# The low-part score matmuls contract over 64 rows instead of 128, and one low-part load per head goes

## The chip, the cores and the metric

One NeuronCore of a Trainium2 chip runs the kernel. Its engines are TensorE (PE, with its weight loads in a row of their own, PEld), VectorE (DVE), ScalarE (ACT), GpSimd (POOL) and SyncE (SP), which here only issues DMAs. The metric is the time of one launch on the device, in microseconds (us); less is better.

## The reference

A trunk of two layers on x of 1 x 1024 x 1024 in float32. Layer 0 is grouped-query attention over a band of two 64-wide chunks, with rotary positions and a learned sink per head ("swa": 16 query heads, 4 key/value heads). Layer 1 is causal softmax attention with a bias from a running sum of log forget gates ("fox": 16 heads). Each is followed by a SwiGLU block of width 2816. Cut to the two places that matter:

```python
# swa: HEAD_DIM = 64
logits = jnp.einsum('bcqhgd,bckhd->bchgqk', q, kb, preferred_element_type=jnp.float32) * (HEAD_DIM ** -0.5)
logits = jnp.where(valid[None, :, None, None, None, :], logits, NEG_INF)
probs = jax.nn.softmax(jnp.concatenate([logits, sink], axis=-1), axis=-1)[..., :-1]
o = jnp.einsum('bchgqk,bckhd->bcqhgd', probs.astype(vb.dtype), vb)

# fox: one block of 128 queries
s = jnp.einsum('bqhd,bkhd->bhqk', qb, k, preferred_element_type=jnp.float32) * scale
s = s + cb[..., None] - cum_k[:, :, None, :]
s = jnp.where((k_pos[None, :] <= q_pos[:, None])[None, None], s, NEG_INF)
p = jax.nn.softmax(s, axis=-1)
return jnp.einsum('bhqk,bkhd->bqhd', p.astype(v.dtype), v)
```

## The kernel before

Every float32 operand of a matmul is split into a high part (what the matmul format keeps) and a low part (the rest), and a product is the sum of several matmuls into one PSUM tile. In the projections and the SwiGLU blocks these are three (high x high, low x high, high x low; `chunk`, L1327 to L1329), each with 128 contracted rows. They fill most of the run.

A score contracts over the head dimension, 64, while the array has 128 rows. The kernel puts the two parts one above the other. In fox, the tile `key` holds the high part of K in its rows 0 to 63 and the low part in its rows 64 to 127. `q_hi` holds the high part of Q twice, in either half, so that one matmul over 128 rows gives q_hi times (k_hi + k_lo). `q_lo` holds the low part of Q twice as well, so that the second matmul gives q_lo times (k_hi + k_lo). In swa the roles are swapped: `swa_q` has the high part of Q above its low part, `swa_k_hi` and `swa_k_lo` have a part of K twice. A third matmul in bfloat16, `ident_bf` times a mask, adds the causal or band mask (fox: on the diagonal piece alone).

The two attentions are loops over units (fox: 16 heads; swa: 4 groups of four query heads). Each unit has steps over tiles of 128 queries: six steps in fox (with `tiles` (0, 1), (2, 3), 4, 5, 6, 7), eight in swa. Fox cuts its scores in pieces of at most 512 keys, 12 pieces to a head, so 192 low-part matmuls of L1423 in the program; swa has four to a step, 128 of L1435 in all. In a step

- PE turns the probabilities of step s (`transposes`, L1455), issues the scores of a later step (`qk`, four ahead in fox, three in swa; L1422, L1423, L1426 and L1434, L1435, L1437), and multiplies with V for a group already split (`pv`, L1473, L1474 and L1479 to L1481);
- DVE takes the scores out of PSUM with their row minimum of the negated score (L1000, L1006), splits off low parts (`fox_p_lo` L1039, `swa_p_lo` L1042, `o_lo` L1051 and L1056) and, in fox, adds the two halves of the result (`joint` L1067);
- ACT does the exponentials (L677, L684), the high parts (L700, L703, L712, L717) and, in fox, moves the upper half of the result down (`v_low_part` L726);
- POOL divides by the row sums (L561, L567).

Each engine works off its instructions in the order in which they are written. Semaphores hold it where it needs another engine: `pv` of fox waits for `joint` of the group before (`fox_joined`), since there is one PSUM bank for results.

SP issues the loads. The parts of Q and K of each head come from DRAM scratch tensors that ACT's queue filled, through `load_qk`: in fox six transfers of 64 rows by 1024 (256 KB each), then the gate sums `cum_all` (512 KB, broadcast) and two of V; in swa, two of Q (1024 KB each), four of K and four of V. The second buffer of a head shares its memory with the projection's inputs, so unit 1 of either attention can be loaded only when the last projection is done and stored. `qk` waits at step 0 of a unit until all the unit's Q and K transfers have landed, by a count: `qk_dmas` of them.

Of the kernel before, what the change touches and what calls it, by code (L numbers as in the profile page):

```python
# [6 lines left out]
FP32 = mybir.dt.float32  # L7
# [7 lines left out]
P = 128  # L15
# [5 lines left out]
HD = 64  # L21
# [14 lines left out]
def trunk(nc, x, norm_mix, norm_ffn, swa_w_in, swa_sinks, swa_w_out, fox_w_in, fox_f_bias, fox_w_out,  # L36
# [5 lines left out]
    with ctx:  # L42
        base = (nc.sbuf_base + 63) // 64 * 64

        def at(name, kib, shape, dt=FP32):
            return nc.alloc_sbuf_tensor_at(name, shape, dt, offset=base + int(kib * 1024))
# [28 lines left out]
        swa_q = [at("swa_q0", 16, [P, GQ, SEQ], F32R), at("swa_q1", 64, [P, GQ, SEQ], F32R)]  # L75
        swa_k_hi = [at("swa_k_hi0", 152, [P, SEQ], F32R), at("swa_k_hi1", 80, [P, SEQ], F32R)]
        swa_k_lo = [at("swa_k_lo0", 156, [P, SEQ], F32R), at("swa_k_lo1", 84, [P, SEQ], F32R)]
# [74 lines left out]
        def sem(name):  # L152
            return ctx.enter_context(nc.semaphore(name))
# [71 lines left out]
        def wait(eng, s, value):  # L225

            if not (isinstance(value, int) and value <= 0):
                eng.wait_ge(s, value)
# [14 lines left out]
        def half(h):  # L243
            return slice(h * HALF, (h + 1) * HALF)
# [11 lines left out]
        class Attention:  # L256
            def __init__(self, name):
                self.fox = name == "fox"
                self.units = FOX_H if self.fox else SWA_KV
                self.qk, self.v = (fox_qk, fox_v) if self.fox else (swa_qk, swa_v)  # L260
                self.qk_dmas, self.v_dmas = (6, 2) if self.fox else (6, 4)

                self.qk_in = [sem(f"{name}_qk_in{e}") for e in range(2)]
                self.v_in = [sem(f"{name}_v_in{e}") for e in range(2)]
                self.qk_done = sem(f"{name}_qk_done")
                self.max_done = sem(f"{name}_max_done")
                self.exp_done = sem(f"{name}_exp_done")
                self.sum_done = sem(f"{name}_sum_done")
                self.inv_done = sem(f"{name}_inv_done")
                self.norm_done = sem(f"{name}_norm_done")  # L270
                self.t_done = sem(f"{name}_t_done")
                self.ph_done = sem(f"{name}_ph_done")
                self.t_free = sem(f"{name}_t_free")
                self.pv_done = sem(f"{name}_pv_done")
                self.oh_done = sem(f"{name}_oh_done")
                self.o_free = sem(f"{name}_o_free")

                self.tiles = [(0, 1), (2, 3), (4,), (5,), (6,), (7,)] if self.fox else [(t,) for t in range(TT)]
                self.steps = len(self.tiles)
                self.rings = 6 if self.fox else 4  # L280

                self.ahead = dict(qk=4, scores=4, exps=3, inverse=3, norm=3) if self.fox else \
                    dict(qk=3, scores=3, exps=2, inverse=1, norm=1)


                self.blocks = [[[(0, 0, 1), (1, 0, 2)]], [[(2, 0, 3)], [(3, 0, 4)]]] + \
                    [[[(t, 0, 4)], [(t, 4, t - 3)]] for t in range(4, TT)] if self.fox else [[1]] + [[0, 1]] * (TT - 1)
                self.fills = [len(b) for b in self.blocks]
                self.unit_fills = sum(self.fills)
                self.groups = TT // 2 if self.fox else TT  # L290

                n = 2 * self.unit_fills
                self.turns = [T_BANKS[i % 3] for i in range(n)]
                if n % 3 == 1:
                    self.turns[-1] = T_BANKS[1]
# [59 lines left out]
        def rows(e):  # L355
            return slice(e * HD, (e + 1) * HD)

        def fox_w(t):
            return (t + 1) * P

        def fox_at(t):

            return {1: P, 3: HALF}.get(t, 0)
# [10 lines left out]
        def fox_operands(u, e):  # L374

            if isinstance(u, int) and u == 0:
                return fox_first
            return [b[e] for b in (fox_q_hi, fox_q_lo, fox_k, fox_values)]
# [12 lines left out]
        def _(sp):  # L391
# [12 lines left out]
            def load_qk(a, u, e):  # L404
                hi, lo = a.qk

                wait(sp, a.qk_done, a.steps * (u - 1))
                if a.fox:
                    q_hi, q_lo, k = fox_operands(u, e)[:3]
                    for r in range(2):  # L410
                        sp.dma_start(q_hi[rows(r), :].bitcast(FP32), hi[bass.ds(u * HD, HD), :]).then_inc(a.qk_in[e], 16)
                        sp.dma_start(k[rows(r), :].bitcast(FP32), a.qk[r][bass.ds((FOX_H + u) * HD, HD), :])\
                            .then_inc(a.qk_in[e], 16)
                        sp.dma_start(q_lo[rows(r), :].bitcast(FP32), lo[bass.ds(u * HD, HD), :]).then_inc(a.qk_in[e], 16)

                    wait(sp, a.max_done, a.steps * (u - 1))
                    sp.dma_start(cum_all[e][:, :], cum_scr[bass.ds(u, 1), :].to_broadcast([P, SEQ])).then_inc(cum_in[e], 16)
                    return
                load_q(a, u, e)
                load_k(a, u, e)  # L420

            def load_q(a, u, e):
                for r in range(2):
                    sp.dma_start(swa_q[e][rows(r), :, :].bitcast(FP32),
                                 a.qk[r][2 * u * P:(2 * u + 2) * P, :].rearrange("(g p) n -> p g n", p=HD))\
                        .then_inc(a.qk_in[e], 16)

            def load_k(a, u, e):
                at0 = slice((SWA_Q + u) * HD, (SWA_Q + u + 1) * HD)
                for r in range(2):  # L430
                    sp.dma_start(swa_k_hi[e][rows(r), :].bitcast(FP32), a.qk[0][at0, :]).then_inc(a.qk_in[e], 16)
                    sp.dma_start(swa_k_lo[e][rows(r), :].bitcast(FP32), a.qk[1][at0, :]).then_inc(a.qk_in[e], 16)

            def load_v(a, u, e, pi):

# [878 lines left out]
        def _(pe):  # L1314
            T = nc.tensor
# [90 lines left out]
            def qk(a, u, e, s):  # L1406
                n = a.count(u, s)
                at0 = s % 2 * SEQ

                wait(pe, a.max_done if a.fox else a.exp_done, n - 1)  # L1410
                if s == 0:

                    pe.wait_ge(a.qk_in[e], 8 * a.qk_dmas * (u - e + 2))
                if a.fox:
                    q_hi, q_lo, key = fox_operands(u, e)[:3]
                    for t in a.tiles[s]:
                        qs, w = slice(t * P, (t + 1) * P), fox_w(t)
                        for cc in range(0, w, HALF):
                            ww = min(HALF, w - cc)
                            ps = psum[:, at0 + fox_at(t) + cc:at0 + fox_at(t) + cc + ww]  # L1420
                            diagonal = cc + ww == w
                            T.matmul(ps, q_hi[:, qs], key[:, cc:cc + ww], start=True, stop=False)  # L1422
                            last = T.matmul(ps, q_lo[:, qs], key[:, cc:cc + ww], start=False,  # L1423
                                            stop=not diagonal)
                            if diagonal:
                                last = T.matmul(ps[:, ww - P:ww], ident_bf[:, :], causal_bf[:, :], start=False,  # L1426
                                                stop=True)
                else:
                    qs = slice(s * P, (s + 1) * P)
                    k0 = (s - 1) * P if s else 0  # L1430
                    w0 = 0 if s else P
                    for g in range(GQ):
                        ps = bank[s % 2 * 2 + g % 2][:, g // 2 * 2 * P + w0:(g // 2 + 1) * 2 * P]
                        T.matmul(ps, swa_q[e][:, g, qs], swa_k_hi[e][:, k0:(s + 1) * P], start=True, stop=False)  # L1434
                        T.matmul(ps, swa_q[e][:, g, qs], swa_k_lo[e][:, k0:(s + 1) * P], start=False,  # L1435
                                 stop=False)
                        last = T.matmul(ps, ident_bf[:, :], band_bf[:, w0:2 * P], start=False, stop=True)  # L1437
                last.then_inc(a.qk_done, 1)
# [121 lines left out]
            for t in range(TT):  # L1560
# [4 lines left out]
                for k in range(KD):  # L1565
                    at0 = t % 2 * D + k * P
                    last = T.transpose(psum[:, at0:at0 + P], start_x[t % 4][:, k * P:(k + 1) * P], ident[:, :])
# [18 lines left out]
            for h in range(2):  # L1586
                for k in range(KD):
# [3 lines left out]
                    last = T.matmul(dst, wf_lo[:, k, :], h_hi[:, k, half(h)], start=False, stop=k == KD - 1)  # L1591
# [9 lines left out]
            for t in range(TT):  # L1601
# [5 lines left out]
                for k in range(KD):  # L1607
                    last = T.transpose(out_bank(t)[:, k * P:(k + 1) * P], x_fin[:, k, t * P:(t + 1) * P], ident[:, :])
# [43 lines left out]
```

## Time and profile before

| | |
|---|---|
| median of 3 runs | 2532.71 us (2529.8 to 2533.84) |
| the profiled execution, its own time | 2529.8 us |
| its span | 2527.8 us |
| PE busy | 2426.9 us (96%) |
| DVE busy | 1201.2 us (48%) |
| ACT busy | 803.5 us (32%) |
| POOL busy | 346.0 us (14%) |
| granted TensorE clock, mean | 0.988 |

Busy shares are means over the whole span. The projections and SwiGLU blocks keep PE alone busy, while in the swa attention (about 208 to 335 us from the start of the span) and the fox attention (about 1437 to 1690 us) four engines share the work. The end of a matmul is modelled in the trace, so the distance from one start to the next says more about its cost than its duration does: a 128x512 matmul has a duration of 0.39 us, and the next one starts 0.23 us after it.

### The profile page before, as it was taken

The numbers are of one execution on the slowest core, as the hardware profiler recorded it, in microseconds if no ns is written. First come the engines' busy times: TensorE is split into PE (matmuls) and PEld (weight loads), VectorE is DVE, ScalarE is ACT, GpSimd is POOL, SyncE is SP. The second block draws the span as 40 slices with busy tenths as digits, with TensorE's granted clock in tenths as the row PEclk, the third lists the DMA queues.
The fourth block names the chain that finished last, engine by engine and source line by source line (L and its number), as shares of the span: only waits on it lengthen the run. The fifth ranks groups of instructions, "written<-read, shape, count | busy, mean of one in ns | idle before, by whom it ended". The sixth has DMA issues, their size and how long they took to land.

```text
span 2527.8 us, 33472 instructions
## 1 busy us (share of the span) xinstructions
PE 2426.9 (96%) x11716; PEld 2012.1 (80%) x11716; DVE 1201.2 (48%) x1932; ACT 803.5 (32%) x1576; POOL 346.0 (14%) x247
## 2 busy tenths in 40 slices
PE   4998999999999999999999899999999999999998
PEld 3776778888888888887888788878888888888887
DVE  7797954333233323344533499974333223323332
ACT  3116953211012112233222289973222112111223
POOL 3232422000000000021000156642000000000012
PEclk8999999999999999999999999999999999999999
DMA  5258431111111111122443677742111111111112
GB/s 187 84 174 202 91 101 50 42 50 50 50 50 42 51 49 50 47 89 82 151 149 125 192 180 174 173 127 74 43 50 50 50 41 50 46 54 50 42 47 79
DMA packets 277137, 220.44 MB, mean 87 GB/s; under 512 B 63297, under 2 KB 252097, under 8 KB 275921
## 3 DMA queue, kind: packets, MB, share of 16 engines
q1 hardware_dynamic: 259168, 171.07, 25.4%
q10 hardware_dynamic: 17904, 48.53, 5.3%
q8 instruction: 38, 0.62, 0.1%
q14 instruction: 27, 0.21, 0.0%
HBM read 169.18 MB, written 50.40 MB: 87 GB/s over the span
## 4 chain that ended last, share of the span: by engine, by line
PE 84%; DVE 9%; ACT 3%; issue 2%; ACTq 1%; POOL 1%; DMA 0%; SPq 0%; DVEq 0%
PE psum L1327 25%; PE psum L1328 25%; PE psum L1329 25%; PE psum L1455 2%; DVE work_b L1219 2%; PE psum L1473 2%; PE psum L1474 1%; PE psum L1422 1%; PE psum L1423 1%; DVE neg_max L1006 1%; DVE swa_p_lo L1042 1%; DVE o_lo L1056 1%; DVE start_h L1185 1%; DVE ssq L1195 1%; POOL score L567 1%
## 5 line engine op out<-in xcount | busy, mean ns | idle before, releaser
L1327 PE MATMUL psum<-h_hi,w_hi 128*128 128x512 f32 x1984 | 778.3, 392 | 14.4 <-DVE w_lo L936 14.4
L1329 PE MATMUL psum<-h_hi,w_lo 128*128 128x512 f32 x1984 | 774.0, 390 | 0.0
L1328 PE MATMUL psum<-h_lo,w_hi 128*128 128x512 f32 x1984 | 774.0, 390 | 0.0
L1327 PEld LDWEIGHTS psum<-h_hi,w_hi 128*128 128x128 f32 x1984 | 373.9, 188 | 96.3 <-issue 17.5
L1328 PEld LDWEIGHTS psum<-h_lo,w_hi 128*128 128x128 f32 x1984 | 374.0, 188 | 78.0 <-issue 1.0
L1329 PEld LDWEIGHTS psum<-h_hi,w_lo 128*128 128x128 f32 x1984 | 373.6, 188 | 78.2
L630 ACT ACTIVATE w_hi<-w_raw 128x1024 fp32r<-128x1024 f32 x188 | 197.3, 1049 | 449.9 <-PE psum L1329 444.6
L936 DVE TENSOR_TENSOR w_lo<-w_raw,w_hi 128x1024 fp32r<-128x1024 f32 x188 | 239.3, 1273 | 133.7 <-ACT w_hi L630 128.0
L1327 PE MATMUL psum<-hid_hi,w_hi 128*128 128x512 f32 x704 | 273.9, 389 | 0.0
L1328 PE MATMUL psum<-hid_lo,w_hi 128*128 128x512 f32 x704 | 273.9, 389 | 0.0
L1329 PE MATMUL psum<-hid_hi,w_lo 128*128 128x512 f32 x704 | 273.9, 389 | 0.0
L1111 DVE TENSOR_TENSOR x_t<-psum,x_t 128x512 f32 (+1 forms) x128 | 88.4, 691 | 373.7 <-PE psum L1329 365.2
L561 POOL TENSOR_TENSOR score<-score,inv_l 128x128 f32<-128x128 f32 (+7 forms) x128 | 155.2, 1223 | 375.5 <-DVE inv_l L1023 375.4
L965 DVE TENSOR_TENSOR work_a<-psum,rstd 128x512 f32<-128x512 f32 x108 | 74.3, 691 | 262.2 <-PE psum L1329 232.4
L965 DVE TENSOR_TENSOR work_b<-psum,rstd 128x512 f32<-128x512 f32 x88 | 60.6, 691 | 278.2 <-PE psum L1329 278.2
L797 ACT ACTIVATE hid_hi<-work_b 128x512 f32 (+1 forms) x88 | 54.3, 632 | 427.8 <-DVE work_b L1153 427.8
L594 POOL COPY ssq<-sq 128x512 f32<-128x512 f32 x8 | 5.6, 704 | 1343.4 <-ACT sq L771 1343.4
L791 ACT ACTIVATE work_a<-work_a 128x512 f32<-128x512 f32 x88 | 55.4, 632 | 318.2 <-DVE work_a L965 318.2
L1328 PEld LDWEIGHTS psum<-hid_lo,w_hi 128*128 128x128 f32 x704 | 132.1, 188 | 27.5
L1327 PEld LDWEIGHTS psum<-hid_hi,w_hi 128*128 128x128 f32 x704 | 132.1, 188 | 27.4
L1329 PEld LDWEIGHTS psum<-hid_hi,w_lo 128*128 128x128 f32 x704 | 132.1, 188 | 27.4
L1455 PE MATMUL psum<-ident,score 128*128 128x128 f32 x816 | 117.0, 280 | 13.8 <-POOL score L567 8.8
(153 smaller groups left out, 3028.3 us busy)
## 6 DMA issues: line engine op xcount, KB each, us to landing
w_raw<-in_ffn_w_gate_up SPq DMA_DIRECT2D x88, 512.0 KB, 3.7
w_raw<-in_ffn_w_down SPq DMA_DIRECT2D x32, 448.0 KB, 3.7
w_raw<-in_fox_w_in SPq DMA_DIRECT2D x24, 512.0 KB, 4.0
x_t<-x_scr SPq DMA_DIRECT2D x8, 1024.0 KB, 6.9
w_raw<-in_ffn_w_down SPq DMA_DIRECT2D x16, 512.0 KB, 3.9
fox_qk_hi<-part_hi ACTq DMA_DIRECT2D x16, 512.0 KB, 2.6
fox_qk_lo<-part_lo ACTq DMA_DIRECT2D x16, 512.0 KB, 3.8
cum_all<-cum_scr SPq DMA_DIRECT2D x16, 512.0 KB, 7.7
```

The costliest lines, as they stand in the source:

```text
L561: last = nc.gpsimd.tensor_tensor(sc, sc, inv_l[sl][:, i:i + 1].to_broadcast([P, fox_w(t)]), ALU.mult)
L630: nc.scalar.activation(w_hi[p][:, :, :], w_raw[p][:, :, :], ACT.Copy).then_inc(w_high, 1)
L791: nc.scalar.activation(work_a[:, half(h)], work_a[:, half(h)], ACT.Silu)\
L797: nc.scalar.activation(hid_hi[:, bass.ds(j, 1), half(h)], work_b[:, half(h)].unsqueeze(1), ACT.Copy).then_inc(hid_hi_done, 1)
L936: V.tensor_tensor(w_lo[p][:, :, :], w_raw[p][:, :, :], w_hi[p][:, :, :].bitcast(FP32), ALU.subtract)\
L965: V.tensor_tensor(dst[:, half(h)], src, rstd[:, half(h)], ALU.mult).then_inc(evac_done, 1)
L1111: V.tensor_tensor(xs, bank[2 * p + h].unsqueeze(1), xs, ALU.add).then_inc(evac_done, 1)
L1219: last = V.tensor_copy(work_b[32 * b:32 * b + 32, :], work_a[32 * (b ^ 1):32 * (b ^ 1) + 32, :])
L1327: T.matmul(bank[2 * p + h], w_hi[p][:, k, :], mh[:, k, half(h)], start=k == 0, stop=False)
L1328: T.matmul(bank[2 * p + h], w_hi[p][:, k, :], ml[:, k, half(h)], start=False, stop=False)
L1329: last = T.matmul(bank[2 * p + h], w_lo[p][:, k, :], mh[:, k, half(h)], start=False, stop=k == n - 1)
L1455: last = T.transpose(tb[:, b * P:(b + 1) * P], score[sl][:, at0:at0 + P], ident[:, :])
```

## The change

The low-part score matmul of fox reads the rows 0 to 63 of `q_lo` and of `key`, and that of swa the rows 0 to 63 of `swa_q` and `swa_k_lo`; the product of the two low parts falls away. With it, `q_lo` and `swa_k_lo` are loaded into their rows 0 to 63 alone, and `qk_dmas` falls from six to five in both attentions.

```diff
-                self.qk_dmas, self.v_dmas = (6, 2) if self.fox else (6, 4)
+                self.qk_dmas, self.v_dmas = (5, 2) if self.fox else (5, 4)
...
                         sp.dma_start(k[rows(r), :].bitcast(FP32), a.qk[r][bass.ds((FOX_H + u) * HD, HD), :])\
                             .then_inc(a.qk_in[e], 16)
-                        sp.dma_start(q_lo[rows(r), :].bitcast(FP32), lo[bass.ds(u * HD, HD), :]).then_inc(a.qk_in[e], 16)
+                    sp.dma_start(q_lo[rows(0), :].bitcast(FP32), lo[bass.ds(u * HD, HD), :]).then_inc(a.qk_in[e], 16)
...
                 for r in range(2):
                     sp.dma_start(swa_k_hi[e][rows(r), :].bitcast(FP32), a.qk[0][at0, :]).then_inc(a.qk_in[e], 16)
-                    sp.dma_start(swa_k_lo[e][rows(r), :].bitcast(FP32), a.qk[1][at0, :]).then_inc(a.qk_in[e], 16)
+                sp.dma_start(swa_k_lo[e][rows(0), :].bitcast(FP32), a.qk[1][at0, :]).then_inc(a.qk_in[e], 16)
...
                             T.matmul(ps, q_hi[:, qs], key[:, cc:cc + ww], start=True, stop=False)
-                            last = T.matmul(ps, q_lo[:, qs], key[:, cc:cc + ww], start=False,
+                            last = T.matmul(ps, q_lo[rows(0), qs], key[rows(0), cc:cc + ww], start=False,
                                             stop=not diagonal)
...
                         T.matmul(ps, swa_q[e][:, g, qs], swa_k_hi[e][:, k0:(s + 1) * P], start=True, stop=False)
-                        T.matmul(ps, swa_q[e][:, g, qs], swa_k_lo[e][:, k0:(s + 1) * P], start=False,
+                        T.matmul(ps, swa_q[e][rows(0), g, qs], swa_k_lo[e][rows(0), k0:(s + 1) * P], start=False,
                                  stop=False)
```

The order of the instructions on PE, DVE, ACT and POOL is the same in both kernels; SP's is not. Before, SP issues this for fox's head 1 (`fox_q_hi_78`, `fox_q_lo_80` and `fox_k_82` are the second buffers, `cum_all_138` and `fox_values_68` its gate sums and V):

```order
L411 DMA fox_q_hi_78<-fox_qk_hi 64x1024
L412 DMA fox_k_82<-fox_qk_hi 64x1024
L414 DMA fox_q_lo_80<-fox_qk_lo 64x1024
L411 DMA fox_q_hi_78<-fox_qk_hi 64x1024
L412 DMA fox_k_82<-fox_qk_lo 64x1024
L414 DMA fox_q_lo_80<-fox_qk_lo 64x1024
L417 DMA cum_all_138<-cum_scr 128x1024
L440 DMA fox_values_68<-fox_v_hi 128x8x64
L440 DMA fox_values_68<-fox_v_lo 128x8x64
```

After the change SP issues for the same head:

```order
L411 DMA fox_q_hi_78<-fox_qk_hi 64x1024
L412 DMA fox_k_82<-fox_qk_hi 64x1024
L411 DMA fox_q_hi_78<-fox_qk_hi 64x1024
L412 DMA fox_k_82<-fox_qk_lo 64x1024
L414 DMA fox_q_lo_80<-fox_qk_lo 64x1024
L417 DMA cum_all_138<-cum_scr 128x1024
L440 DMA fox_values_68<-fox_v_hi 128x8x64
L440 DMA fox_values_68<-fox_v_lo 128x8x64
```

One of the two `q_lo` transfers is gone; the other is still the last of those that `qk` waits for, with five ahead of `cum_all` in place of six.

In swa, the loads of K for unit 1 (`swa_k_hi_90` and `swa_k_lo_92`), with what stands around them on SP, differ like this:

```order
 L424 DMA swa_q_88<-swa_qk_hi 64x4x1024
 L424 DMA swa_q_88<-swa_qk_lo 64x4x1024
-L431 DMA swa_k_hi_90<-swa_qk_hi 64x1024
-L432 DMA swa_k_lo_92<-swa_qk_lo 64x1024
-L431 DMA swa_k_hi_90<-swa_qk_hi 64x1024
+L431 DMA swa_k_hi_90<-swa_qk_hi 64x1024 x2
 L432 DMA swa_k_lo_92<-swa_qk_lo 64x1024
 L446 DMA v_hi_74<-swa_v_hi 128x8x64 x2
```

Here too one transfer of four falls away and the low part of K comes last.

## Rows read from the trace of the kernel before

**Rows 1.** The page: span, and busy time of each engine with its share.

```profile
span 2527.8 us, 33472 instructions
PE 2426.9 (96%) x11716; PEld 2012.1 (80%) x11716; DVE 1201.2 (48%) x1932; ACT 803.5 (32%) x1576; POOL 346.0 (14%) x247
```

**Rows 2.** Busy time by stretch: swa, then fox; engine busy (count), clock, DMA share, GB/s.

```profile
240.00:270.00 30.00, 28.04 (x189) 22.52 (x187) 28.19 (x67) 27.07 (x98) 13.47 (x8) 1.00 0.76 151
1437.00:1455.00 18.00, 9.84 (x63) 7.79 (x63) 11.44 (x32) 10.55 (x27) 7.11 (x7) 0.90 0.80 237
1520.00:1580.00 60.00, 55.79 (x425) 49.25 (x425) 58.28 (x164) 56.85 (x143) 38.38 (x32) 1.00 0.76 171
```

**Rows 3.** PE's groups, fox, 1460 to 1640 us: shape, count, busy, mean ns, idle before.

```profile
L1473 PE MATMUL psum<-fox_p_hi,fox_values 128*128 128x256 f32 x222 | 56.2, 288 | 11.4 <-DVE joint L1067 11.0
L1423 PE MATMUL psum<-fox_k,fox_q_lo 128*128 128x512 f32 (+1 forms) x142 | 47.2, 345 | 0.0
```

**Rows 4.** Chain that ended last, 1460 to 1640 us, by line.

```profile
by line: PE psum L1455 18.4%; PE psum L1473 15.9%; PE psum L1474 14.0%; issue 10.2%; PE psum L1423 9.8%; PE psum L1422 9.8%; ACT score L677 3.3%; ACT fox_p_hi L700 2.9%; ACT v_low_part L726 2.8%; DVE joint L1067 2.8%; PE psum L1426 2.3%; AC
```

**Rows 5.** The same chain within one head, 1500 to 1518 us: start, length, what.

```profile
1502.15 0.39 PE psum L1473
...
1504.16 0.18 PE psum L1423
...
1510.83 0.18 PE psum L1423
...
1513.15 0.13 PE psum L1474
...
1517.49 0.43 DVE joint L1067
...
1517.97 0.39 PE psum L1473
```

**Rows 6.** DVE's groups of fox with idle time before them, 1460 to 1640 us.

```profile
L1039 DVE TENSOR_TENSOR fox_p_lo<-psum,fox_p_hi 128x256 fp32r<-128x256 f32 (+1 forms) x142 | 72.7, 551 | 3.3 <-ACT fox_p_hi L700 1.3
L1067 DVE TENSOR_TENSOR joint<-psum,v_low_part 64x256 f32<-64x256 f32 x47 | 19.4, 412 | 0.9
```

**Rows 7.** Chain that ended last in swa, 260 to 275 us: two steps of DVE.

```profile
262.91 1.29 DVE swa_p_lo L1042 x2
264.20 1.14 DVE neg_max L1006
...
266.95 1.29 DVE swa_p_lo L1042 x2
```

**Rows 8.** PE's groups, swa, 240 to 330 us.

```profile
L1435 PE MATMUL psum<-swa_k_lo,swa_q 128*128 128x256 f32 (+1 forms) x89 | 24.8, 278 | 0.0
L1455 PE MATMUL psum<-ident,score 128*128 128x128 f32 x172 | 23.6, 279 | 5.2 <-POOL score L567 4.7
```

**Rows 9.** Timeline of PE where 128 weight columns turn into 16.

```profile
1178.80 0.39 PE L1328 MATMUL psum<-h_lo,w_hi 128*128 128x512 f32 x1
1179.03 0.39 PE L1329 MATMUL psum<-h_hi,w_lo 128*128 128x512 f32 x1
1179.25 0.40 PE L1589 MATMUL psum<-h_hi,wf_hi 128*16 128x512 f32 x1
1179.49 0.40 PE L1590 MATMUL psum<-h_lo,wf_hi 128*16 128x512 f32 x1
```

**Rows 10.** Timeline of the weight loads at the same place.

```profile
1178.80 0.19 PEld L1329 LDWEIGHTS psum<-h_hi,w_lo 128*128 128x128 f32 x1
1179.03 0.09 PEld L1589 LDWEIGHTS psum<-h_hi,wf_hi 128*16 128x16 f32 x1
```

**Rows 11.** Chain at fox's head 1, 1439 to 1456 us.

```profile
1447.27 0.60 SPq L412
...
1447.91 6.35 DMA fox_q_lo<-fox_qk_lo
```

**Rows 12.** Waits, 1448 to 1456 us: total, times, longest.

```profile
PE psum L1422 <- DMA fox_q_lo<-fox_qk_lo: 5.5, 1, 5.5
```

## The prediction

> **What bounds the kernel now.** I read the page first, for the spread of the work: PE is busy in 96% of a span of 2527.8 us, DVE in 48% [rows 1]. The change touches only the two attentions, so I then asked for the busy time of their stretches [rows 2]. A reader is to see that four engines are full there at once: of 60 us of fox, DVE is busy for 58.3, ACT for 56.9 and PE for 55.8, and of 30 us of swa DVE has 28.2, PE 28.0 and ACT 27.1. The share alone doesn't tell which of them sets the pace, so next comes the chain that ended last.
>
> In fox, from 1460 to 1640 us, most of the chain is PE's, and the low-part score matmul L1423 is 9.8% of it [rows 4]. These 180 us hold 142 of those matmuls [rows 3], 12 to a head, so 11.8 heads of 15.2 us each, and L1423's part of the chain is 0.098 x 180 / 11.8 = 1.49 us per head. One low-part matmul occupies PE for less than its modelled duration: the 128x512 ones start 0.23 us apart with a duration of 0.39 [rows 9], 0.16 too much; the mean of 0.345 [rows 3] is thus about 0.185 us, and twelve are 2.2 us. So 1.49 / 2.2, two thirds or **8 of the 12** low-part matmuls of a head, lie on the chain. The chain within one head shows it too [rows 5]: from 1502.15 to 1513.28 us PE works without a wait, through the low-part matmuls at 1504.16 to 1510.83 and others between, then ACT and DVE finish the last group of the head up to `joint` at 1517.49, and PE goes on at 1517.97. In that last part, PE issues the other four low-part matmuls off the chain and then waits: 11.4 us before L1473, 0.97 per head [rows 3], and 1.1 with the 0.16 of the modelled end.
>
> DVE is nearly as tight: its waits in the same 180 us are 3.3 + 0.9 us for these two groups [rows 6], and by the stretch of 60 us it is idle for at most 1.7 us, 0.43 us per head [rows 2]. Whatever PE would gain, fox can thus gain about 0.4 us per head; what PE loses on the eight, fox loses.
>
> In swa the chain runs through DVE: the same instruction L1042 stands there at 262.91 and 266.95, so a step is 4.04 us with DVE's work back to back [rows 7]. PE waits 5.2 us for POOL in 172 / 8 = 21.5 steps [rows 8], 0.24 us per step, and with the modelled end of the 128x512 matmul ahead of it 0.24 + 0.16 = **0.40 us of slack**. Four low-part matmuls lie in a step.
>
> **The change part by part.** *The matmuls.* None is removed: 192 of L1423 and 128 of L1435 stay, in the same order, with as many columns of weights and as many columns streamed; only the contracted rows go from 128 to 64. No row of this trace has a matmul over 64 rows. Let c be what one low-part matmul costs PE more than now, with the two changes of the used part of the array around it (128 to 64 rows and back). Then fox pays per head the larger of 8c and 12c - 1.1 us, in 16 heads, and swa 4c - 0.40 us per step where that is above zero, in 32 steps.
>
> The nearest rows for c are those where the used part of the array changes in columns: at 1179.03 us comes a matmul with 128 weight columns, at 1179.25 the first with 16. The distance is 0.22 us, against 0.23 between the two ahead of it and 0.24 behind [rows 9]. The weight load of the new shape still runs beside the matmul before it, at 1179.03 [rows 10]. This change costs nothing. From it I take c = 0 for the sum. The lower bound comes from PE's time for half of the rows: if it halved, c = -0.09 us; fox would then gain no more than DVE's 0.43 us per head, 16 x 0.43 = 6.9 us, and swa nothing, since DVE bounds it. The upper bound comes from everything that PE now hides at a change: the 0.16 us of a matmul's tail and the 0.19 us of a weight load [rows 9, 10], at two changes, c = 0.70 us. Fox: 12 x 0.70 - 1.1 = 7.3 us per head, 117 us; swa: 2.8 - 0.4 = 2.4 us per step, 77 us; together 194 us.
>
> The Trainium skill speaks against the change here. "TensorEngine Tiling (Array Packing)", section "Key Properties", says that a change of tiling mode, as opposed to a change of the tile within a mode, drains TensorE, and its list of modes has both the 64-row and the 32-column ones. The rows of this trace do not bear it out for columns, at 0.22 us against 0.23. By the rule the sum would be that of the first rival below.
>
> *The loads.* SP issues 16 transfers of 256 KB less in fox and 4 less in swa. One place is on a path, fox's head 1: PE waits 5.5 us for the last `q_lo` transfer [rows 12], which was issued at 1447.91 us, 0.64 after the one before [rows 11], and took 6.35 us to land. Now it is the fifth instead of the sixth. If the issue counts, it comes 0.64 us earlier; if the bytes do, 0.256 MB at 237 GB/s [rows 2] is 1.1 us. I take 0.9 us, once. In swa, from 240 to 330 us, no wait for a transfer shows on PE [rows 8], and in fox's steady part none either [rows 3]; DMA is busy for 76% there [rows 2], so a load more or less is covered by the 15.2 us of the head computed meanwhile. Were that cover gone, it would be a wait of about 1.1 us per head. What is late next at head 1 is the start of its own scores, since `cum_all` and V come behind `q_lo` as before, each moved forward by the same 0.6 to 1.1 us, and DVE's first read waits for `cum_all`.
>
> *DVE, ACT, POOL* have the same instructions. The product of the low parts that is left out was part of a matmul that remains, so nothing is saved there.
>
> **The sum.** Against the profiled execution's own 2529.8 us: 0 for the matmuls, -0.9 for the loads, 2528.9 us. The median of the runs shown is 2.9 us above that execution, so I forecast 2531.8 us. A measurement of this kernel can't tell 0.2%, 5 us, from no change; the forecast is well inside.
>
> **The rivals.** *The change of rows empties the array.* Results of a 64-row matmul could leave the array sooner than those of the 128-row one ahead of it, which writes to the same PSUM tile, so PE could let the first end before the second starts. For it speaks that rows and not columns set how long results travel, so the rows on columns needn't hold for it; against it, those same rows, the only ones with any change of shape. At the tail's 0.16 us per change c = 0.32 us: fox 12 x 0.32 - 1.1 = 2.7 us per head, 44 us; swa 1.28 - 0.40 = 0.88 us per step, 28 us; less 0.9: +71 us, 2603 us. At half of this tail c = 0.16 us: fox 1.28 x 16 = 20.5, swa 0.24 x 32 = 7.7, +27 us, 2560 us. It decides the sign from c = 0.05 us up, where fox's 8 x 0.05 x 16 = 6.4 us exceed the gain and the 5 us. Swa begins to pay at c = 0.10 us.
>
> *Half the rows, half the time.* If the low-part matmul takes PE half as long, fox goes to DVE's bound: -6.9 - 0.9 us, 2525 us. For it: 8 of 12 lie on the chain. Against it: two matmuls with 16 columns of weights in place of 128 keep their 0.23 us, so a smaller used part of the array is not faster [rows 9].
>
> *The loads are worth more.* If head 1's wait is a matter of crowded DMA engines, the missing transfer could bring all of 2 us; with the steady state covered this gives 2531 us, no other verdict than the forecast. That the change doesn't do what it says would show in the shape of L1423: 128 rows still, and then 2531.8 us too.
>
> **How the numbers follow.** Forecast, c within 0.03 us of nothing: 0.50. The array empties, c from 0.05 up: 0.43, of which 0.12 lie above c = 0.25, some 2590 us. Half the time: 0.07. Slower by over 0.2% is 0.43, within 0.50, faster 0.07. The forecast's own range is 2527 to 2537 us; since the slower case has almost as much chance, the range for 8 in 10 goes on to 2590.
>
> **What would show it.** In the profile after, L1423 and L1435 with 64 rows; the distance from a start of L1422 to that of L1423 and on to the next: 0.23 us for 512 columns if c = 0. If the array empties, these distances grow, the weight load of L1423 starts later than its neighbour's matmul, and PE's wait before L1473 shrinks from 0.97 us per head towards nothing, while DVE's and ACT's idle time grows. The wait for `fox_q_lo` at head 1 falls from 5.5 to about 4.6 us. The forecast is wrong if the fox stretch, 1437 to 1690 us, is more than 5 us longer.

## The result and the profile after

The changed kernel takes 2595.22 us in the median of 4 runs (2593.2 to 2597.19), the kernel before 2532.32 us (2529.8 to 2533.84): a ratio of **1.0251, with a 95% interval of 1.0236 to 1.0265**. It is slower by 63 us, and the forecast of 2531.8 us and its range up to 2590 us both missed. Of the prediction's rivals the first, a price at each change of rows, is what happened; that the price is the array running empty is shown below only in part. The rival had priced it at +27 us for a half and +71 us for a full tail per change.

The page of the changed kernel, first the span and the busy times that answer to [rows 1]:

```profile
span 2592.6 us, 33438 instructions
PE 2521.0 (97%) x11716; PEld 2036.8 (79%) x11716; DVE 1211.6 (47%) x1932; ACT 806.6 (31%) x1576; POOL 347.0 (13%) x247
```

PE has the same 11716 matmuls and is busy for 94 us more; the other engines have the work they had. Where it went is seen by stretch. These are the columns of [rows 2]: PE, PEld, DVE, ACT and POOL with their counts, the granted clock, the share of the DMA engines, GB/s. The first two rows are the start of swa, the third its steady part, then the start of fox and 60 us of its middle:

```profile
215.00:225.00 10.00, 6.88 (x22) 4.12 (x20) 2.72 (x8) 3.58 (x16) 2.90 (x2) 0.50 1.13 227
225.00:240.00 15.00, 15.00 (x66) 10.71 (x65) 9.77 (x24) 8.97 (x30) 3.79 (x2) 0.73 0.88 180
240.00:270.00 30.00, 30.00 (x161) 21.68 (x160) 24.64 (x56) 23.33 (x86) 12.29 (x7) 1.00 0.53 115
1464.00:1482.00 18.00, 14.27 (x64) 8.75 (x64) 11.66 (x32) 10.83 (x27) 7.16 (x7) 0.92 0.81 238
1550.00:1610.00 60.00, 59.24 (x365) 43.92 (x364) 50.40 (x140) 48.81 (x120) 32.42 (x26) 1.00 0.58 134
```

In both attentions PE is now the only full engine. DVE has fallen from 28.2 of 30 us to 24.6 and from 58.3 of 60 us to 50.4, and PE gets 365 matmuls done in 60 us of fox where it did 425. From the first to the last matmul on attention's tiles, swa takes 168.6 us where it took 140.2, and fox 300.6 where it took 262.9: +28.4 and +37.7 us. The rest of the program is as before.

The groups of PE and of DVE in fox, 1490 to 1670 us (10 heads; the last field is the idle time before the group and what ended it), answer to [rows 3] and [rows 6]:

```profile
L1423 PE MATMUL psum<-fox_k,fox_q_lo 64*128 64x512 f32 (+2 forms) x120 | 52.6, 438 | 0.0
L1422 PE MATMUL psum<-fox_k,fox_q_hi 128*128 128x512 f32 (+2 forms) x120 | 51.4, 429 | 0.0
L1473 PE MATMUL psum<-fox_p_hi,fox_values 128*128 128x256 f32 x192 | 48.4, 287 | 2.0 <-DVE joint L1067 1.5
L1039 DVE TENSOR_TENSOR fox_p_lo<-psum,fox_p_hi 128x512 fp32r<-128x512 f32 (+2 forms) x120 | 61.2, 550 | 5.3 <-ACT fox_p_hi L700 4.0
L1067 DVE TENSOR_TENSOR joint<-psum,v_low_part 64x256 f32<-64x256 f32 x40 | 16.7, 417 | 12.8 <-ACT v_low_part L726 11.8
```

The low-part matmul has 64 rows (`64*128`), as it should. PE's wait before L1473 has shrunk from 0.97 to 0.2 us per head, and DVE, which hardly waited, now waits 12.8 + 5.3 us in these 10 heads, for ACT, which in turn waits for PE. The chain of the same stretch has turned with it; L1423 alone is 21.4% of it, where it was 9.8% [rows 4]:

```profile
by line: PE psum L1423 21.4%; PE psum L1455 19.5%; PE psum L1422 15.5%; PE psum L1473 14.3%; PE psum L1474 13.3%; PE psum L1426 5.4%; issue 3.1%; DVE joint L1067 2.3%; ACT v_low_part L726 1.9%; DVE o_lo L1051 1.8%; DVE neg_max L1000 0.5%; D
```

The price of one change of rows can be read off a single step. Here are the scores of one tile of 640 keys in the timeline of the kernel before (start, length, what), with two pieces and a mask, and the weight loads of the same instructions:

```profile
1513.81 0.48 PE L1422 MATMUL psum<-fox_k,fox_q_hi 128*128 128x512 f32 x1
1514.12 0.39 PE L1423 MATMUL psum<-fox_k,fox_q_lo 128*128 128x512 f32 x1
1514.35 0.40 PE L1422 MATMUL psum<-fox_k,fox_q_hi 128*128 128x512 f32 x1
1514.59 0.39 PE L1423 MATMUL psum<-fox_k,fox_q_lo 128*128 128x512 f32 x1
1514.82 0.23 PE L1426 MATMUL psum<-causal_bf,ident_bf 128*128 128x128 bf16 x1
...
1513.89 0.19 PEld L1423 LDWEIGHTS psum<-fox_k,fox_q_lo 128*128 128x128 f32 x1
1514.12 0.19 PEld L1422 LDWEIGHTS psum<-fox_k,fox_q_hi 128*128 128x128 f32 x1
1514.36 0.19 PEld L1423 LDWEIGHTS psum<-fox_k,fox_q_lo 128*128 128x128 f32 x1
```

And the same step in the changed kernel:

```profile
1533.19 0.48 PE L1422 MATMUL psum<-fox_k,fox_q_hi 128*128 128x512 f32 x1
1533.60 0.50 PE L1423 MATMUL psum<-fox_k,fox_q_lo 64*128 64x512 f32 x1
1534.03 0.50 PE L1422 MATMUL psum<-fox_k,fox_q_hi 128*128 128x512 f32 x1
1534.46 0.50 PE L1423 MATMUL psum<-fox_k,fox_q_lo 64*128 64x512 f32 x1
1534.89 0.23 PE L1426 MATMUL psum<-causal_bf,ident_bf 128*128 128x128 bf16 x1
...
1533.60 0.18 PEld L1423 LDWEIGHTS psum<-fox_k,fox_q_lo 64*128 64x128 f32 x1 [0.25 <-issue]
1534.03 0.19 PEld L1422 LDWEIGHTS psum<-fox_k,fox_q_hi 128*128 128x128 f32 x1 [0.24 <-issue]
1534.46 0.18 PEld L1423 LDWEIGHTS psum<-fox_k,fox_q_lo 64*128 64x128 f32 x1 [0.24 <-issue]
```

The distance between starts is 0.43 us where it was 0.23. In the kernel before, the weight load of each float32 matmul starts while the one ahead of it runs (1513.89, 1514.12, 1514.36) and is done before it is needed. Now a weight load starts together with its own matmul (1533.60, 1534.03, 1534.46) and not earlier, after a quarter of a microsecond in which the weight path stood still. It happens in both directions, into the 64-row matmul and out of it. The start of a load alone doesn't prove a cost: the load of the bfloat16 mask starts with its own matmul in the kernel before too, at 1514.82, and yet the mask stands only 0.23 us behind the matmul ahead. The distance between starts is what counts. From the first start to that of the mask, the two pieces take 1.70 us, up from 1.01: 0.69 us for two low-part matmuls. It is less where the distance was long before: in swa, one group of high, low and mask takes 0.646 us from start to start, up from 0.360 (medians of the two traces), and of the 0.360 the step from high to low alone is 0.20. A group of the kernel before:

```profile
286.28 0.36 PE L1434 MATMUL psum<-swa_k_hi,swa_q 128*128 128x256 f32 x1
286.48 0.28 PE L1435 MATMUL psum<-swa_k_lo,swa_q 128*128 128x256 f32 x1
286.60 0.28 PE L1437 MATMUL psum<-band_bf,ident_bf 128*128 128x256 bf16 x1
```

The order of the matmuls is the same in both kernels, so each low-part matmul can be set against itself, from the start ahead of it to the start behind. So measured c, the price per low-part matmul in the prediction's terms, is 0.28 us on average in swa and 0.31 us in fox, and 0.23 to 0.40 us by place.

The loads did what was asked. PE's wait at head 1 [rows 12] is now

```profile
PE psum L1422 <- DMA fox_q_lo<-fox_qk_lo: 3.5, 1, 3.5
```

2.0 us less than before, against the 0.9 us that I had taken. Part of it is that PE arrives later itself, since its own scores of head 0 have grown: from SP's first issue to the landing of the last transfer it is 8.1 us where it was 9.4. The runs below agree. From SP's first issue to PE's start on head 1 it is 8.3 to 8.7 us in the three traces with five transfers and a wait of PE for the last one, and 9.6 to 10.0 us in the six with six. The dropped transfer is thus worth 0.9 to 1.7 us there.

### The profile page after: what moved, and what is told of

Its sections match the earlier page's. It is cut to its first block, busy times and chain, and to the rows that moved or that the text cites. A ratio compares the mean times of both kernels' runs of the same rounds, so it can differ in the third digit from the quotient of the medians.

```text
span 2592.6 us, 33438 instructions
## 1 busy us (share of the span) xinstructions
PE 2521.0 (97%) x11716; PEld 2036.8 (79%) x11716; DVE 1211.6 (47%) x1932; ACT 806.6 (31%) x1576; POOL 347.0 (13%) x247
## 4 chain that ended last, share of the span: by engine, by line
PE 90%; DVE 6%; ACT 1%; issue 1%; ACTq 1%; DMA 0%; POOL 0%; SPq 0%; DVEq 0%
PE psum L1327 24%; PE psum L1329 24%; PE psum L1328 24%; PE psum L1455 3%; PE psum L1423 2%; DVE work_b L1219 2%; PE psum L1422 2%; PE psum L1435 2%; PE psum L1473 2%; PE psum L1474 1%; PE psum L1437 1%; PE psum L1434 1%; DVE start_h L1185 1%; PE psum L1426 1%; DVE ssq L1195 1%
```

## The experiments

Each kernel is told as a change to the kernel before, unless said otherwise; times are medians, ratios are to the kernel before on the same chip.

**The matmuls without the loads.** Both matmuls of the change, none of its load edits.

```diff
-                            last = T.matmul(ps, q_lo[:, qs], key[:, cc:cc + ww], start=False,
+                            last = T.matmul(ps, q_lo[rows(0), qs], key[rows(0), cc:cc + ww], start=False,
...
-                        T.matmul(ps, swa_q[e][:, g, qs], swa_k_lo[e][:, k0:(s + 1) * P], start=False,
+                        T.matmul(ps, swa_q[e][rows(0), g, qs], swa_k_lo[e][rows(0), k0:(s + 1) * P], start=False,
```

> The kernel before with the low-part score matmuls over 64 rows, all six loads kept. Theory A (each change between 128 and 64 contracted rows stops PE: it can't load the next weights ahead and lets the matmul in flight end, about 0.18 to 0.20 us a change): all of the slowdown stays, and the loads of the change were worth the 2.0 us by which the wait for fox_q_lo at head 1 fell (5.5 to 3.5), so 2597 us. Rival B (the slowdown comes from the loads: their order or number holds PE): 2532 us.

Measured: 2598.07 us, ratio 1.0264 (1.0247 to 1.0282). The whole slowdown is the matmuls'. The loads are worth the difference to the changed kernel, 2.9 us by the medians, but the two intervals overlap, so no more is shown than that they don't cost.

**The same matmuls, fewer changes.** The changed kernel with another order within a step, so that 64-row matmuls follow each other. No sum is opened in a PSUM bank while another is open there, so the second half runs backwards (low part first). `high`, `low` and `masked` issue the matmul of that name for group g, with (start, stop) flags. In fox, the pieces of a step are put together in the same way. In swa:

```diff
-                    for g in range(GQ):
-                        ps = bank[s % 2 * 2 + g % 2][:, g // 2 * 2 * P + w0:(g // 2 + 1) * 2 * P]
-                        T.matmul(ps, swa_q[e][:, g, qs], swa_k_hi[e][:, k0:(s + 1) * P], start=True, stop=False)
-                        T.matmul(ps, swa_q[e][rows(0), g, qs], swa_k_lo[e][rows(0), k0:(s + 1) * P], start=False,
-                                 stop=False)
-                        last = T.matmul(ps, ident_bf[:, :], band_bf[:, w0:2 * P], start=False, stop=True)
+                    for g in (0, 1):
+                        high(g, True)
+                    for g in (0, 1):
+                        masked(g, False)
+                    for g in (0, 1):
+                        low(g, False, True)
+                    for g in (2, 3):
+                        low(g, True, False)
+                    for g in (2, 3):
+                        high(g, False)
+                    for g in (2, 3):
+                        last = masked(g, True)
```

> The changed kernel with the matmuls of one step put in another order, so that its 64-row matmuls stand in one row behind one another: two changes of rows per step in place of eight in swa, and 12 per head in place of 24 in fox; the same products. Theory A (a price per change of rows): swa pays 0.37 us per step, less than PE's 0.40 us of slack, so nothing; fox 6 runs x 0.33 us, two thirds of them on the chain, 1.3 us x 16 = 21 us; less 2 us for the loads: 2551 us. Rival B (a 64-row matmul is slower by itself, whoever its neighbours are): 2595 us as before the regrouping.

Measured: 2547.22 us, ratio 1.006 (1.0044 to 1.0077), within 4 us of the first theory; the rival's 2595 us is out. Three quarters of the slowdown are gone with the same 64-row matmuls. A step of swa in its timeline:

```profile
285.40 0.48 PE L1455 MATMUL psum<-swa_k_hi,swa_q 128*128 128x256 f32 x2
285.72 0.40 PE L1462 MATMUL psum<-band_bf,ident_bf 128*128 128x256 bf16 x2
286.04 0.73 PE L1458 MATMUL psum<-swa_k_lo,swa_q 64*128 64x256 f32 x4
286.71 0.50 PE L1455 MATMUL psum<-swa_k_hi,swa_q 128*128 128x256 f32 x2
```

The four 64-row matmuls now take 0.67 us together, and the two masks ahead of them, which the first of them waits for, 0.32 us. The near hit was in part luck, as two misses offset each other: swa's stretch was 6.4 us longer (I had expected 0) and fox's 10.7 (I had expected 21).

**A control for the order.** The same new order with 128 rows and all loads; the edit is shown against the regrouped kernel, in fox it is the same.

```diff
-                        T.matmul(parts[g], swa_q[e][rows(0), g, qs], swa_k_lo[e][rows(0), k0:(s + 1) * P], start=start,
+                        T.matmul(parts[g], swa_q[e][:, g, qs], swa_k_lo[e][:, k0:(s + 1) * P], start=start,
```

> A control for the regrouping: the order of matmuls of the regrouped kernel, with 128 rows and all loads as before, so no change of rows at all. Theory A (the regrouped kernel's 15 us over before are its remaining changes of rows, 12 per head and two per swa step): 2532 us, and up to 2 us off by the order. Rival E (the new order itself costs, and 64-row matmuls in a run cost nothing): 2547 us.

Measured: 2529.67 us, ratio 0.9997 (0.9988 to 1.0007). Its timeline at the same kind of place:

```profile
284.94 0.39 PE L1462 MATMUL psum<-band_bf,ident_bf 128*128 128x256 bf16 x2
285.09 0.72 PE L1458 MATMUL psum<-swa_k_lo,swa_q 128*128 128x256 f32 x4
285.64 0.40 PE L1455 MATMUL psum<-swa_k_hi,swa_q 128*128 128x256 f32 x2
```

The two masks take 0.15 us and the four matmuls 0.55, so the pair of changes around four 64-row matmuls costs 0.17 + 0.12 = 0.29 us, what it costs around a single one. The order itself costs nothing, so the 15 us of the regrouped kernel come with its 64 rows. Between two of the four matmuls it is 0.12 us with 64 rows and with 128 (medians in either trace): half of the rows by themselves make a matmul neither faster nor slower.

**96 rows.** Fewer rows, but more than half; in swa likewise.

```diff
-                            last = T.matmul(ps, q_lo[:, qs], key[:, cc:cc + ww], start=False,
+                            last = T.matmul(ps, q_lo[0:96, qs], key[0:96, cc:cc + ww], start=False,
```

> The kernel before with the low-part score matmuls over rows 0 to 95 (the product of the low parts is summed over half of the head dimension), all six loads kept. Theory A (what costs is the change between a 128-row and a 64-row division of the array): 96 rows need the whole array, no change, 2532 us. Rival C (any other number of rows than that of the neighbour costs, since results leave the array elsewhere or weights load otherwise): 2597 us.

Measured: 2533.08 us, ratio 1.0002 (0.9993 to 1.0012). No price. Its timeline at two pieces:

```profile
1532.77 0.40 PE L1423 MATMUL psum<-fox_k,fox_q_lo 96*128 96x512 f32 x1
1533.01 0.40 PE L1422 MATMUL psum<-fox_k,fox_q_hi 128*128 128x512 f32 x1
1533.25 0.40 PE L1423 MATMUL psum<-fox_k,fox_q_lo 96*128 96x512 f32 x1
```

The starts are 0.24 us apart. Another number of rows than the neighbour's is not what costs.

**32 rows.** The same edit with `0:32`.

> The kernel before with the low-part score matmuls over rows 0 to 31 (half of the head dimension is left out of them), all six loads kept. Theory A (a change of the array's division lets the matmul in flight end and loads the next weights unhidden): the same two steps with 32 rows, the same 0.2 us a change, 2598 us. Rival F (the price is in how much sooner a shorter column of rows gives its results): dearer than at 64 rows, 2610 us or more.

Measured: 2594.85 us, ratio 1.0255 (1.0238 to 1.0272). The same price as with 64 rows, so whether it is 64 or 32 rows doesn't matter, and the rival falls.

**The column change at the place of the row change.** My forecast rested on one place where weight columns change; this puts such a change at every low-part matmul of swa and at 8 of 12 in fox.

```diff
+                            half_q = diagonal
-                            last = T.matmul(ps, q_lo[:, qs], key[:, cc:cc + ww], start=False,
+                            last = T.matmul(ps[0:HD, :] if half_q else ps, q_lo[:, t * P:t * P + (HD if half_q else P)], key[:, cc:cc + ww], start=False,
...
-                        T.matmul(ps, swa_q[e][:, g, qs], swa_k_lo[e][:, k0:(s + 1) * P], start=False,
+                        T.matmul(ps[0:HD, :], swa_q[e][:, g, s * P:s * P + HD], swa_k_lo[e][:, k0:(s + 1) * P], start=False,
```

> The kernel before with 64 weight columns in place of 128 in the low-part score matmuls of swa and in those of fox's diagonal pieces (8 of 12 per head), rows at 128: half of the queries lack their low part there. This puts the column change, which cost nothing once in the trace of before, at the place of the row change. Theory A (rows cost, columns don't): 2532 us, or up to 3 us less where a shorter weight load shows. Rival D (any change of the used part of the array costs, and the one place in the trace of before was special): swa 4 x 0.29 - 0.40 = 0.76 us per step, 24 us, and fox two thirds of 38 us, 25 us: 2581 us.

Measured: 2529.95 us, ratio 0.9992 (0.9982 to 1.0002). Its timeline in swa:

```profile
285.71 0.36 PE L1435 MATMUL psum<-swa_k_hi,swa_q 128*128 128x256 f32 x1
285.91 0.28 PE L1436 MATMUL psum<-swa_k_lo,swa_q 128*64 128x256 f32 x1
286.03 0.28 PE L1438 MATMUL psum<-band_bf,ident_bf 128*128 128x256 bf16 x1
```

The distances are 0.20 and 0.12 us, as in the kernel before. So what I had read in [rows 9], from 128 to 16 columns, holds for 128 to 64 at the place of the change too: this change of columns is free. It just says nothing of rows.

**Of what the price consists.** 64 rows, and at the same places as above 64 columns as well, so that the weights of such a matmul are half as many; fox's line changes in the same way.

```diff
-                        T.matmul(ps, swa_q[e][:, g, qs], swa_k_lo[e][:, k0:(s + 1) * P], start=False,
+                        T.matmul(ps[0:HD, :], swa_q[e][rows(0), g, s * P:s * P + HD], swa_k_lo[e][rows(0), k0:(s + 1) * P], start=False,
```

> The kernel with 64 rows and all loads, and in the low-part matmuls of swa and of fox's diagonal pieces 64 weight columns as well (half of the queries lack their low part there). The weight load of such a matmul lasts 0.14 us by its row instead of 0.18 (between 0.09 for 16 columns and 0.19 for 128). Theory G (part of the price is the next weight load, no longer hidden): the distance from a low-part matmul of 256 columns to the next shrinks from 0.312 us by about 0.05, since half of its weights are missing from the unhidden load; some 2585 us. Rival H (the price is only the pipeline running empty): the distance stays at 0.31 us and the time at 2598 us.

Measured: 2585.0 us, one run. Two groups of its timeline:

```profile
285.42 0.33 PE L1436 MATMUL psum<-swa_k_lo,swa_q 64*64 64x256 f32 x1
285.68 0.28 PE L1438 MATMUL psum<-band_bf,ident_bf 128*128 128x256 bf16 x1
285.72 0.36 PE L1435 MATMUL psum<-swa_k_hi,swa_q 128*128 128x256 f32 x1
286.01 0.33 PE L1436 MATMUL psum<-swa_k_lo,swa_q 64*64 64x256 f32 x1
```

From the low-part matmul to the mask it is 0.259 us (median of 112) where the kernel with 64 rows and 128 columns has 0.313: 0.054 us less for 64 weight columns less. In the kernel with 128 rows the same halving of the columns changed nothing for the pieces of 256 columns (0.122 us both times). It did for swa's pieces of 128: 0.117 us with 128 weight columns, 0.064 with 64. That is 0.053 us, and no rows change: with so few columns streamed, the weight load sets the pace. That the same amount comes off at a change of rows, with pieces of 256 columns, fits the first theory: the weight load is hidden behind a long matmul where the rows stay, and on the path where they change.

**Fox alone.** The changed kernel with swa's matmul and loads as before; shown against the changed kernel, one line of the edit:

```diff
-                self.qk_dmas, self.v_dmas = (5, 2) if self.fox else (5, 4)
+                self.qk_dmas, self.v_dmas = (5, 2) if self.fox else (6, 4)
```

> The changed kernel with swa put back as before (128 rows, four loads of K); fox alone has 64 rows and five loads. Theory A: the two attentions add up. The fox stretch of the changed kernel's trace is 37.7 us longer (262.9 to 300.6 us), so 2532 + 38 - 1 = 2569 us, and swa's stretch is back at 140 us. Rival: the price of the row change in swa is what throttles or delays something outside (the end of swa, the clock): then fox alone gives less than 37 or more than 41 us.

Measured: 2569.03 us, ratio 1.0154 (1.0137 to 1.0171), with swa's stretch at 140.2 us and fox's at 300.6. It is 38 us above the 2530.64 us of the kernel before in the same rounds, inside the rival's 37 to 41. The two attentions add up.

**A version that beats both.** The trace of before showed a wait that the change only shortened: PE stands 5.5 us at head 1 [rows 12], since SP held head 1's loads back until the last strip of V was stored, which head 1 does not need. The chain of the kernel before shows it, with L476 the line of that wait:

```profile
1440.24 4.50 DMA fox_v_lo<-part_lo
...
1444.75 0.03 SPq L476
...
1444.81 0.50 SPq L411
```

This kernel is the one before with those loads ahead of that wait.

```diff
+                if a.fox:
+                    load_unit(a, 1, 1, 0)
                 for p in range(2):
                     sp.wait_ge(stored[p], 16 * (SWA_IN + (FOX_IN if a.fox else 0)))
                 if not a.fox:
                     load_v(a, 0, 0, 0)
-                load_unit(a, 1, 1, 0)
+                    load_unit(a, 1, 1, 0)
```

> The kernel before, with fox's head 1 loaded as soon as the last projection's matmuls are done, ahead of SP's wait for the last stores of V (head 1 needs only strips that were stored before head 0 was loaded). In the trace of before, SP starts these loads at 1444.81 us after the landing of a store, and PE then waits 5.5 us for the last of them. If that wait is all on the path: 5.5 us less, 2527 us. Rival: the loads now run beside the stores of V and slow these, and heads 2 and 3, loaded after them, come late instead; then less than 2 us is won, 2531 us.

Measured: **2524.18 us**, ratio 0.9973 (0.9961 to 0.9984), 7.5 us under the 2531.68 us of the kernel before in the same rounds, where I had expected 5.5. In the two traces the fox stretch is 5.4 us shorter; where the rest comes from is not shown. SP starts at 1439.31 us instead of 1444.81:

```profile
1439.31 0.50 SPq L411 DMA_DIRECT2D fox_q_hi<-fox_qk_hi  x1
...
1444.47 1.11 SPq L414 DMA_DIRECT2D fox_q_lo<-fox_qk_lo  x1
```

No wait of PE for `fox_q_lo` is left in its trace; from 1440 to 1460 us it waits most for POOL, 2.1 us in all. From the third on, the issues of Q and K take longer, 1.1 to 1.4 us each instead of 0.6. They run beside the stores of V, so this may be the rival's mechanism, but they end in time.

## Why the prediction was wrong

**The price of the changes of rows, c, is the step that failed.** I set c = 0 because the nearest rows, those of a change of columns [rows 9, 10], showed no price, and measured it is 0.28 us in swa and 0.31 us in fox. The reading of the rows held; what didn't is the transfer from columns to rows. The experiments with 64 columns and 64 rows at the same place settle this, 2529.95 against 2598.07 us.

**The rule against which I held the rows.** The Trainium skill's "TensorEngine Tiling (Array Packing)", "Key Properties", says that changing the tiling mode drains TensorE. For 128 to 64 or to 32 rows the traces agree (0.43 us between starts for 0.23). With 96 rows, more than its modes of 64 and 32 rows hold, they show no price (0.24 us). With 64 weight columns there was none either, at 2529.95 us; no trace shows in which mode PE ran such a matmul, so this doesn't decide whether the rule holds for columns. I gave the rival 0.43, and a lower chance than to the forecast because the trace contradicted the rule where the two met; it could only do so for columns, and I had named that difference and weighed it too lightly.

**What of the price lies on the path** was right in the main. In fox, 12 x 0.31 - 1.1 = 2.6 us per head by the prediction's own formula, and from head 2 to head 15 the changed kernel falls back by 2.6 us per head (from 2.9 to 36.9 us, by the first low-part matmul of each head). For all 16 heads the formula gives 42 us, where 37.7 were measured: what head 0 loses disappears in PE's wait for head 1's loads, which I had not taken into account. In swa it is 4 x 0.28 - 0.40 = 0.72 us per step, 23 us, and 0.70 us per step were measured from the seventh step on; over the whole of swa it is 28.4 us. The signs named for it are there: the later weight load, PE's vanished wait before L1473, the idle DVE. I had put a full tail and an unhidden weight load at each change as the upper bound, c = 0.70; it is less than half of that. The end of the range was not where its words put it: by the same formulas c = 0.25 is 2581 us, and 2590 us belongs to c = 0.28.

**Swa's start** is a price which no step of the prediction had. At the seventh step the changed kernel is 9.8 us behind, where six steps at 0.70 us are 4.2. It fits a lower clock there: from 215 to 225 us the granted clock is 0.50, all of it at 1.2 GHz, and 0.73 in the next 15 us, while the kernel before has

```profile
215.00:225.00 10.00, 6.91 (x41) 6.00 (x42) 6.54 (x16) 5.73 (x24) 4.79 (x3) 0.83 1.03 204
225.00:240.00 15.00, 14.47 (x102) 12.01 (x101) 14.29 (x36) 14.12 (x49) 6.55 (x4) 1.00 1.08 214
```

In both kernels, PE stands idle for 3 of the first 10 us, while the pipeline of steps starts. The other traces bear it out. The mean granted clock from 207 to 240 us is 0.69 in the changed kernel, 0.74 with the matmuls alone, 0.84 in the regrouped kernel and 0.95 in its control. The first six steps lose 5.6, 3.7, 2.2 and 0.2 us more than their share at the later pace. The two go together; that the clock is the cause was not tried by itself. After that start, the regrouped kernel still loses 0.13 us per step, though its two changes cost 0.29 us and my slack was 0.40. The slack is smaller there than I had read it; why is open.

**The loads** I had at -0.9 us, and read apart from PE's own arrival they are worth 0.9 to 1.7 us. The sign and the place were right, and the size about so.

## What to carry to other kernels

Half the rows is not half the work, and beside full-height matmuls it is a cost: a lone matmul over 64 or 32 rows between matmuls over 128 cost TensorE 0.23 to 0.40 us here, so fill up such a contraction, or put the short matmuls of a step one behind another. A row of the trace that shows no price for a similar change bounds only that change; ask what differs physically before setting the price to zero, and give the unseen cost its own weight in the range. And read each wait at a loop's first turn for what it waits for: here one held back by a store that it didn't need was worth 7.5 us, more than the whole traffic that the change removed.

## What the runs showed of the hardware

- After a change between 128 and 64 rows, the distance from one start to the next is 0.256, 0.314, 0.372 and 0.432 us for 128, 256, 384 and 512 columns streamed (medians, changed kernel, fox's low part to the mask). In the kernel before the same distances are 0.116, 0.122, 0.180 and 0.236 us, so from 256 columns up a change costs 0.19 to 0.20 us, whatever the width; with 128 columns it costs 0.14, where the weight load set the pace before. 64 weight columns less take 0.053 us off, so by proportion the 128 take 0.107 of the 0.20 us, an estimate. What remains, some 0.09 us, I take to be the array running empty; it was not measured alone.
- A lone 64-row matmul makes two such changes, but costs less than 0.40 us more than a 128-row one: 0.28 us on average in swa and 0.31 in fox. Going into the low-part matmul, the distance was often longer before, 0.200 us in swa against 0.122 going out, and so it grew by less.
- The price is the same for 32 rows as for 64 (2594.85 and 2598.07 us), none for 96 (2533.08 us), and none for 64 weight columns (2529.95 us).
- In a run of 64-row matmuls only the ends pay: 0.29 us around four of them as around one. Within it they stand 0.12 us apart with 256 columns streamed, as 128-row ones do.
- With 128 columns streamed and no change of rows, the weight load sets the pace: 0.117 us with 128 weight columns, 0.064 us with 64.
